# Convolution taps, squares and norms, and projection pieces of a hybrid decoder layer placed elsewhere in each round

### What is the reference?

```python
proj = h @ W['w_in'][l]
...
b = jnp.cumsum(gc, axis=2)                       # recurrence, per head
att = jnp.einsum('bhtd,bhsd,bhtsd->bhts', qc, kc, decay)
o = jnp.einsum('bhts,bhsv->bhtv', att, vc) + jnp.einsum('bhtd,bhdv->bhtv', qc * jnp.exp(b), S)
...
oa = _rmsnorm(oa.astype(dt), W['a_norm'][l]) * jax.nn.silu(ga)
...
ob = _sb_attention(qb, k_all, v_all, W['sb_bias'][l], q_pos, k_pos)
...
c = _causal_dwconv(u_full, W['conv_w'][l], W['conv_b'][l])   # 31 taps per channel
c = jax.nn.silu(_layernorm(c, W['ln_g'][l], W['ln_b'][l]))
```

### What does the change do?

The convolution's taps are dealt anew: 17 in place of 21 in the attention steps, 4 in place of 10 in the levels, and 10 at the end, five ahead of the state updates and five behind them. As the taps now run later, the squares (B_OSQ) and norms (B_RS) of the recurrence's output move off the convolution's memory to that of B_B and B_T1, the convolution's store is issued later, and the wait for it passes from ScalarE's output copy to VectorE's end of the round. Unit 8 is split into three pieces: two slices ahead of the last values, two behind them, four ahead of level 0. Units 9, 10 and 11 are dealt in pieces of two to four slices to all seven levels; none stands directly behind the product of level 0.

```diff
-CONV_TAPS = (2,) * 8 + (1,) * 5 + (0,) * 4
-LATE_TAPS = (2, 2, 2, 2, 2, 0, 0)
+CONV_TAPS = (2,) * 4 + (1,) * 9 + (0,) * 4
+LATE_TAPS = (1, 1, 1, 1, 0, 0, 0)
+TAIL_TAPS = (5, 5)
+LEVEL_PIECES = ((1, 0, 4), (1, 4, 8), (2, 0, 3), (2, 3, 6), (2, 6, 8), (3, 0, 3), (3, 3, 5))
...
-B_VA, B_KDT, B_S0, B_O, B_OSQ, B_RS = 9504, 10656, 11808, 12832, 13888, 14944
+B_VA, B_KDT, B_S0, B_O, B_OSQ, B_RS = 9504, 10656, 11808, 12832, B_B, B_T1
...
+                def piece_b(n, a, b):
+                    if A_UNITS + n < units(more):
+                        unit_part(PRE + A_UNITS + n, p, range(a, b))
...
+                    if s == 18:
+                        piece_b(0, 0, 2)
                     if s >= 4 and s % 2 == 0:
                         values(p, s // 2 - 2)
...
+                piece_b(0, 2, 4)
                 staged.wait(pe, p, 3)
                 at_ready.wait(pe, p, 16)
                 o_read.wait(pe, p, 8)
                 turn9(iT, 5).then_inc(ia_turned.sem, 1)
-                half_b(0)
+                piece_b(0, 4, 8)
                 qk_ready.wait(pe, p, 1)
                 va_staged.wait(pe, p, 1)
                 level_product(p, 0, kk, qA, 3, True)
-                half_b(1)
                 for j in range(NL):
                     w_ready.wait(pe, p, j + 1)
...
                     level_product(p, j + 1, wb[j % 2], wb[j % 2], 5 if j % 2 == 0 else 3, sample)
-                    if j < 5:
-                        half_b(2 + j)
-                half_b(7)
+                    piece_b(*LEVEL_PIECES[j])
+                piece_b(3, 5, 8)
...
-                    if j in (0, 2, 4):
+                    if j in (0, 2, 5):
                         stage_unit(A_UNITS + j // 2, p, more)
...
                 ob_stored.wait(act, p, 16)
-                conv_stored.wait(act, p, 48)
                 act.activation(A(B_O, T), banks(5, T), ACT.Copy)
...
                 dve.tensor_tensor(A(B_KD, T), A(B_KD, T), kk, ALU.mult).then_inc(kd_ready.sem, 1)
 
+                for _ in range(TAIL_TAPS[0]):
+                    tap()
                 u_done.wait(dve, p, 1)
...
+                for _ in range(TAIL_TAPS[1]):
+                    tap()
+                assert taps[0] == CW
                 rs_ready.wait(dve, p, 1)
...
                 if more:
                     h_stored.wait(dve, p, 32)
+                    conv_stored.wait(dve, p, 48)
```

More of the change, by code:

```diff
@@ L530, in group @@
                 following(0)
[L531 to L537, removed]
                 if not more:
@@ L556, in group @@
                     branch_gate(1)
+                wait_apart(sp, conv_done.at(p, 1))
+                sp.dma_start(dr["c_d"][bass.ds(p * P, P), :], A(A_ACC, T)).then_inc(conv_stored.sem, 16)
+                sp.dma_start(dr["conv_p"][bass.ds(p * P, P), :],
+                             A(A_U + TP, PAD)).then_inc(conv_stored.sem, 16)
+                sp.dma_start(dr["conv_s"][bass.ds(p * P, P), :, :],
+                             A(A_US, NSEQ * (PAD + TS)).rearrange("p (b t) -> p b t", b=NSEQ)[:, :, TS:])\
+                    .then_inc(conv_stored.sem, 16)
                 wait_apart(sp, oa_ready.at(p, 1))
@@ L1682, in group @@
                         tap()
-                assert taps[0] == CW
                 merge(NL)
```

### Where does the old version spend its time?

How to read it: one execution, slowest core, us unless ns; L and a number is a source line. 1 busy time by engine, 2 the same in 40 slices (tenths; PEclk the granted TensorE clock), 3 DMA queues, 4 the chain that set the end, 5 groups by cost and what they waited for, 6 DMA issues and landing times.

```text
span 2085.7 us, 31843 instructions
## 1 busy us (share of the span) xinstructions
PE 2001.2 (96%) x12798; PEld 1916.3 (92%) x12798; DVE 1158.0 (56%) x1191; ACT 584.3 (28%) x826; POOL 578.5 (28%) x396
## 2 busy tenths in 40 slices
PE   6999999999999999999989999899999999999997
PEld 5988988989888899889889999799999999999996
DVE  4178774797468793787746743743242423323246
ACT  4136413463225612464144323410000000000012
POOL 1222221222212221222123333223333233424234
PEclk9999999999999999999999999999999999999998
DMA  4231114211141212312363423311111111211114
GB/s 149 55 100 52 62 35 122 66 42 62 55 126 42 72 44 73 105 41 72 98 217 115 139 76 134 104 41 46 46 40 50 31 55 35 60 40 45 54 32 177
DMA packets 208083, 157.13 MB, mean 75 GB/s; under 512 B 15715, under 2 KB 194531, under 8 KB 207971
## 3 DMA queue, kind: packets, MB, share of 16 engines
q1 hardware_dynamic: 207970, 155.54, 23.9%
HBM read 120.16 MB, written 35.35 MB: 75 GB/s over the span
## 4 chain that ended last, share of the span: by engine, by line
PE 75%; DVE 11%; issue 4%; ACT 4%; SPq 3%; DMA 2%; POOL 0%; DVEq 0%; POOLq 0%; ACTq 0%
PE psum L440 63%; PE psum L734 2%; SPq L479 1%; DVE arena L1555 1%; PE psum L408 1%; SPq L481 1%; DVE arena L1639 1%; PE psum L724 1%; PE psum L713 1%; PE psum L767 1%; PE psum L790 1%; ACT gate_logits L1113 1%; PE psum L682 1%; DVE arena L1623 1%; PE psum L744 1%
## 5 line engine op out<-in xcount | busy, mean ns | idle before, releaser
L440 PE MATMUL psum<-h_hi,w_hi 128*128 128x352 f32 x2316 | 511.5, 329 | 19.3 <-DVE h_lo L1491 10.0
L440 PE MATMUL psum<-h_hi,w_lo 128*128 128x352 f32 x2220 | 479.7, 324 | 0.0
L440 PE MATMUL psum<-h_lo,w_hi 128*128 128x352 f32 x2220 | 478.5, 324 | 0.0
L440 PEld LDWEIGHTS psum<-h_hi,w_hi 128*128 128x128 f32 x2316 | 389.6, 189 | 38.8 <-issue 24.7
L440 PEld LDWEIGHTS psum<-h_hi,w_lo 128*128 128x128 f32 x2220 | 381.6, 188 | 0.0
L440 PEld LDWEIGHTS psum<-h_lo,w_hi 128*128 128x128 f32 x2220 | 377.7, 188 | 0.0
L382 POOL CAST w_hi<-w_raw 128x1024 fp32r<-128x1024 f32 x60 | 70.6, 1177 | 773.9 <-PE psum L440 755.7
L398 POOL CAST w_hi<-w_raw 128x512 fp32r<-128x512 f32 (+1 forms) x106 | 82.4, 778 | 650.1 <-PE psum L440 528.5
L1442 ACT ACTIVATE hid_hi<-hid 128x1056 fp32r<-128x1056 f32 x30 | 32.6, 1088 | 626.3 <-DVE hid L1852 621.1
L400 POOL TENSOR_TENSOR w_lo<-w_raw,w_hi 128x512 fp32r<-128x512 f32 (+1 forms) x106 | 183.0, 1727 | 8.5
L1868 DVE TENSOR_TENSOR ff_sum<-ff_sum,psum 128x1056 f32<-128x1056 f32 x52 | 65.2, 1255 | 206.6 <-PE psum L440 206.6
(11 more groups left out here) (307 smaller groups left out, 2899.4 us busy)
## 6 DMA issues: line engine op xcount, KB each, us to landing
w_raw<-in_w_in SPq DMA_DIRECT2D x60, 512.0 KB, 4.0
w_raw<-in_w_ff SPq DMA_DIRECT2D x32, 512.0 KB, 4.0
w_raw<-in_w_ff SPq DMA_DIRECT2D x64, 256.0 KB, 2.7
g_d<-gate_logits SPq DMA_DIRECT2D x24, 528.0 KB, 3.0
gates<-g_d SPq DMA_DIRECT2D x24, 528.0 KB, 3.7
arena<-in_xT SPq DMA_DIRECT2D x8, 528.0 KB, 6.7
x_again<-in_xT SPq DMA_DIRECT2D x1, 4224.0 KB, 14.3
x_d<-x_again SPq DMA_DIRECT2D x3, 1408.0 KB, 5.4
```

The source lines that it names most:

```text
L440: mm = pe.matmul(ps[:, b0 + g, 0:GW], w[:, k, :], x[:, k, g * GW:(g + 1) * GW], start=(k == 0 and w is w_hi and x is xh), stop=(k == kt - ...
```

### How long did it take before?

| what | value |
| --- | --- |
| time, median of 3 runs | 2088.07 us (2087.41 to 2088.38) |
| the profiled execution: its time; its span | 2087.54 us; 2085.7 us |
| TensorE busy (matmul) | 2001.2 us, 96% |
| VectorE busy | 1158.0 us, 56% |
| ScalarE busy; GpSimd busy | 584.3 us; 578.5 us, 28% each |
| one convolution tap, mean of 120 | 1374 ns |
| half a unit (4 slices) in the second round, first to last matmul | 537.57 to 543.35 us |
| mean granted clock of TensorE | 0.992 |

### What happened to the run time?

The edit cost 0.60% of the run time.

| what | before | after |
| --- | --- | --- |
| time, median (lowest to highest of 4) | 2087.74 us (2087.20 to 2088.38) | 2100.34 us (2097.36 to 2102.62) |
| ratio to before, 95% interval | | 1.0060 (1.0047 to 1.0072) |
| span of the profiled execution | 2085.7 us | 2098.1 us |
| TensorE busy; idle (span less busy) | 2001.2; 84.5 us | 2010.2; 87.9 us |
| mean granted clock of TensorE | 0.992 | 0.986 |

The kernel became about 12.6 us slower. The span grew by 12.4 us, and only 3.4 us of that is idle time of TensorE. The other 9.0 us are busy time for the same matmuls: they ran slower. By place, the four rounds lost 8.9 us (1059.4 less 1050.5), the start of the branch projections another 2.1 us, and the rest of the program 1.4 us.

A forecast was written before the change was run, and what follows sets the result against it. The prediction took TensorE, busy for 96% of the span, as the bound: 17 to 20 us filled less 15 to 16 us opened, about 4 us gained, giving 2084 us, range 2078 to 2090.

The forecast's parts named there:

- those that it opens: New TensorE waits in the four rounds: about 15 us behind level 0, perhaps 1 us for three more piece switches.
- pricing the hole by its length: Behind the product of level 0, TensorE has no work for 3.7 us a round; four rounds lose about 15 us.
- The stated way to the other side: Later level 0 product delays following levels, VectorE doesn't catch up: 2 us more lost per round, 2092 us; slower given 0.16.
- What it fills: TensorE waits removed: some 13 us at level products, about 4 before the last values, 1 to 3 around their turn.
- some 13 us of waits at the level products: In the recurrence's levels, pieces longer than the merge and fewer VectorE taps remove some 13 of 13.1 us.
- about 4 of the 5.0 us ahead of the last values: Two slices placed where TensorE waits 5.0 us for a transpose's eviction remove about 4 us.
- 1 to 3 us at the turn of the values: Around the turn of the values, another 1 to 3 us of TensorE waits go.
- The ten taps at the end were to cost nothing: Five taps take 6.9 us; VectorE idles over 12 us on average at each round's state updates and norm.
- the convolution's store to have time until the norm is through: At the end of each round, the later convolution store has until the norm is through; no size given.

### Why was the prediction wrong?

The forecast set the waits of TensorE that the change fills, 17 to 20 us, against those that it opens, 15 to 16 us, and came to 2084 us, a gain of about 4 us (the middle of its own terms is 3). Measured were 2100.34 us, a ratio of 1.0060.

**The main cause: moving unit 8 took the work from behind the product of level 0, and TensorE's granted clock halved in the hole that this left.** In each round TensorE idled 4.07 us there, and the product behind took 3.78 us (3.33 in the last round) where it had taken 1.95; in the second round its granted clock was 0.50. That move alone, put into the kernel before, gave 2104.38 us (ratio 1.0072); everything else of the change without it gave 2084.38 us (0.9979). With the hole filled by matmuls that nobody needs, the next product came no sooner, the clock stayed at 1.00, and the kernel took 2093.36 us (1.0024): some 7.5 us of the loss were clock, not waiting. In the profiled executions that filling gave back 9.0 us by the end of the fourth round, all that the rounds had lost: the branch projections began at 1050.39 us, as before (1050.45), in place of 1059.38.

**The step that failed: pricing the hole by its length.** The forecast said that VectorE's merge, difference and multiplications behind level 0 leave TensorE without work for 3.7 us a round, 15 us in all. That was right: 4.07 us and 16.3 us. The sum stopped there. It took each matmul behind the hole at its old duration, but they lost 2.9 us in the second round and about 10 us in all four, until the clock was back. The trace before gave a warning: at the start of the branch projections TensorE waits 4.20 us, and the triple behind takes 1.25 us in place of 0.65:

```profile
1074.24 1.25 PE L440 MATMUL psum<-o_hi,w_hi 128*128 128x352 f32 x3 [4.20 <-POOL w_lo L400]
```

The stated way to the other side was that VectorE doesn't catch up and each round loses 2 us more than forecast. Each round did lose about 3.2 us more than forecast (8.9 us lost in four, where about 4 us were to be gained), but for another reason: VectorE caught up, and at the following levels TensorE waits 4.0 us in all.

**What it fills: right in kind, too large in one place.** The forecast had some 13 us of waits at the level products go, about 4 of the 5.0 us ahead of the last values, and 1 to 3 us at the turn of the values. All of the 5.0 us went, and so did a wait of 1.6 us at the turn. Of 13.1 us at the levels, 9.1 went and 4.0 stayed, at the product of the last level. The forecast said that a piece longer than the merge would hide it. It didn't look at ScalarE. After, last round, last two levels (start us, duration us):

```profile
1019.79 1.05 ACT L1120 ACTIVATE gate_logits<-psum 128x1056 f32<-128x1056 f32 x1 [6.52 <-PE psum L442]
1020.74 1.08 ACT L1265 ACTIVATE arena<-arena 128x1056 f32<-128x1056 f32 x1
...
1021.85 2.70 DVE L1676 TENSOR_TENSOR arena<-ua 128x1024 f32<-128x1024 f32 x2 [3.58 <-ACT arena L1265]
...
1026.89 0.17 DVE L1648 COPY_PREDICATED arena<-level_masks,psum 32x32 f32<-32x32 uint8 x1
1027.20 2.02 PE L792 MATMUL psum<-arena 128*128 128x128 f32 x16 [0.99 <-DVE arena L1648]
```

ScalarE stands in its order at the eviction of unit 10, which waits 6.52 us for TensorE's piece; the last level's exponential comes behind it, VectorE's operands behind that (3.58 us), the merge behind them, and TensorE waits 0.99 us. That this order causes the wait is read from the timeline; no run moved the eviction.

**The ten taps at the end were to cost nothing, and the convolution's store to have time until the norm is through: right for the taps in three rounds, wrong for the store.** VectorE's waits for state updates and norm fell from 49.9 to 27.9 us and from 61.9 to 27.2 us, and with unit 8 put back the kernel with the late taps was faster than before (0.9979). But the forecast read the room as an average of over 12 us: in the last round VectorE waited only 5.84 us at the norm, five taps take 6.57 us, and the norm's product came 0.6 us later. There, too, the convolution's store was issued at 1067.43 us, the load that waits for it at 1074.06 us, and the loads of gates and weights stand behind that in the same queue: TensorE waited 6.32 us for a branch weight in place of 4.20.

```profile
1085.29 1.25 PE L442 MATMUL psum<-o_hi,w_hi 128*128 128x352 f32 x3 [6.32 <-POOL w_lo L402]
```

With unit 8 put back and the last round's late taps all put ahead of the state updates, that wait was 4.26 us and the kernel took 2082.06 us (0.9969).

**The sum as measured**, in the profiled executions: 8.9 us in the rounds, 2.1 us at the branch projections, 1.4 us behind them, 12.4 us of span. Most of the last 1.4 us is clock as well: 1.1 us of them fall at the start of the MLP, where single matmuls took 0.49 us in place of 0.32 and the granted clock was 0.50 in place of 1.00. Windows there, after and then before (from:to, length, busy us of each engine, granted clock, DMA share, GB/s):

```profile
1348.00:1351.00 3.00, 3.00 (x11) 2.84 (x11) 3.00 (x4) 1.15 (x3) 0.00 (x0) 0.50 1.03 353
```

```profile
1336.00:1340.00 4.00, 3.87 (x22) 3.58 (x23) 3.84 (x5) 1.76 (x5) 0.00 (x0) 1.00 0.89 298
```

TensorE's waits just ahead of that place are the same in both (0.68 us three times and 0.18 us), so they alone don't decide it; why the clock fell in one execution and not in the other stays open.

### What carries over to other kernels?

A wait of the matrix engine in an otherwise dense stretch can have two prices: its length, and the matmuls behind it while the clock is low. Here the waits of 4.07 us paid both, those of 0.99 us at the last level only the first. Before dealing work anew, mark each place where the engine depends on a chain through another engine, and leave work right behind the product that starts the chain; here half a unit stood there before, and the change used it as a filler elsewhere. Read the room for moved work in the tightest round, not as an average over rounds. Where a store moves later, look at what stands behind its waiter in the same queue, above all in the last round.

### What did the runs show of the hardware?

- Matmuls without use made the kernel faster: 15.4 us of them in four rounds, put into idle time of 16.3 us, brought the time from 1.0060 to 1.0024 of the kernel before, as the clock stayed at 1.00 in all four.
- Waits of 4.07 us (before the level product) and of 4.20, 4.26 and 6.32 us (before a branch weight) were followed by matmuls at about half speed; behind those of 0.99 us the product took 2.02 us, near its usual 1.95. At the start of the MLP the clock fell to 0.50 in the changed kernel and stayed at 1.00 in the kernel before, behind the same waits of 0.18 to 0.68 us.
- Two levels of clock show in single rows: triples of 0.65 us at 1.00, and 1.08 to 1.25 us behind a hole.
